# Experts of 96 slots in plain float32, and the first weight unit behind x

**Trace summary.** One profiled execution on the slowest core, in us unless ns is written; L12 is line 12 of the kernel. 1 busy time (PEld: TensorE's weight loads), 2 busy tenths in 40 slices (PEclk: granted clock), 3 DMA queues, 4 the chain that ended last, 5 costly groups with the idle time before them and its releaser, 6 DMA issues.

```text
span 1315.2 us, 18060 instructions
## 1 busy us (share of the span) xinstructions
PE 1282.6 (98%) x7203; PEld 980.4 (75%) x7203; DVE 858.9 (65%) x1003; ACT 709.7 (54%) x866; POOL 40.5 (3%) x59
## 2 busy tenths in 40 slices
PE   8999999999999999999999999999999999999897
PEld 7879999989888788733588888873358888887333
DVE  6976455565576799710499989982049998999100
ACT  7455444445435678600478777870047887787000
POOL 6400000010000000000000000000000000000000
PEclk9999999999999999999999999999999999999999
DMA  9298555644325599999999999999999999999897
GB/s 292 107 309 298 178 180 188 192 160 155 103 96 176 206 350 391 335 381 402 409 410 405 405 409 409 401 390 348 402 409 409 408 403 409 409 402 398 301 406 286
DMA packets 149859, 418.49 MB, mean 318 GB/s; under 512 B 9168, under 2 KB 48776, under 8 KB 149768
## 3 DMA queue, kind: packets, MB, share of 16 engines
q1 hardware_dynamic: 149544, 416.72, 84.0%
q10 hardware_dynamic: 224, 0.54, 0.1%
HBM read 416.19 MB, written 1.05 MB: 317 GB/s over the span
## 4 chain that ended last, share of the span: by engine, by line
PE 86%; DMA 5%; DVE 4%; SPq 3%; ACT 2%; issue 1%; DVEq 0%; ACTq 0%
PE bank L975 23%; PE bank L976 22%; PE bank L977 22%; PE bank L1316 9%; DMA ring<-in_moe_w_gate 3%; SPq L585 2%; PE bank L1409 2%; DMA ring<-in_moe_w_down 1%; PE bank L1078 1%; PE bank L1347 1%; DVE wlo L526 1%; PE bank L1266 1%; ACT whi L520 1%; DMA ring<-in_ev_w_in 1%; PE bank L1439 0%
## 5 line engine op out<-in xcount | busy, mean ns | idle before, releaser
L526 DVE TENSOR_TENSOR wlo<-ring,whi 128x1024 fp32r<-128x1024 f32 x538 | 647.8, 1233 | 136.6 <-ACT whi L520 128.7
L520 ACT ACTIVATE whi<-ring 128x1024 fp32r<-128x1024 f32 x538 | 563.1, 1060 | 182.8 <-PE bank L977 169.7
L975 PE MATMUL bank<-whi,xhi 128*128 128x512 f32 x624 | 248.7, 399 | 4.0 <-DVE wlo L526 3.8
L977 PE MATMUL bank<-whi,xlo 128*128 128x512 f32 x624 | 244.5, 392 | 0.0
L976 PE MATMUL bank<-wlo,xhi 128*128 128x512 f32 x624 | 244.4, 392 | 0.0
L975 PE MATMUL bank<-xhi,whi 128*128 128x256 f32 x608 | 174.3, 287 | 6.8 <-DVE xlo L1480 4.4
L976 PE MATMUL bank<-xlo,whi 128*128 128x256 f32 x608 | 172.7, 284 | 0.0
L977 PE MATMUL bank<-xhi,wlo 128*128 128x256 f32 x608 | 172.6, 284 | 0.0
L1316 PE MATMUL bank<-ring,arena 128*64 128x512 f32 (+1 forms) x768 | 150.3, 546 | 3.1 <-issue 3.1
L975 PE MATMUL bank<-whi,hhi 128*128 128x512 f32 x384 | 150.9, 393 | 1.5 <-DVE wlo L526 1.5
L976 PE MATMUL bank<-wlo,hhi 128*128 128x512 f32 x384 | 149.6, 390 | 0.0
(11 more groups left out here) (252 smaller groups left out, 957.2 us busy)
## 6 DMA issues: line engine op xcount, KB each, us to landing
ring<-in_moe_w_gate SPq DMA_DIRECT2D x112, 1024.0 KB, 14.6
ring<-in_moe_w_up SPq DMA_DIRECT2D x112, 1024.0 KB, 14.1
ring<-in_moe_w_down SPq DMA_DIRECT2D x112, 1024.0 KB, 14.5
ring<-in_od_w_in SPq DMA_DIRECT2D x12, 1024.0 KB, 5.2
ring<-in_ffn_w_gate SPq DMA_DIRECT2D x11, 1024.0 KB, 7.8
ring<-in_ffn_w_up SPq DMA_DIRECT2D x11, 1024.0 KB, 5.3
ring<-in_ffn_w_down SPq DMA_DIRECT2D x11, 1024.0 KB, 4.9
ring<-in_ev_w_in SPq DMA_DIRECT2D x6, 1024.0 KB, 9.7
```

The source lines that it names most:

```text
L520: eng.activation(split_half(whi, u, h), raw_half(u, h), ACT.Copy).then_inc(hi_ready, 1)
L526: eng.tensor_tensor(split_half(wlo, u, h), raw_half(u, h), split_half(whi, u, h).bitcast(F32), ALU.subtract).then_inc(lo_ready, 1)
L975: pe.matmul(dst, lhs[0], rhs[0], start=start, stop=False)
L977: return pe.matmul(dst, lhs[1], rhs[0], start=False, stop=stop)
```

**Starting point.**

| what | value |
|---|---|
| median of 3 runs | 1315.15 us (1313.03 to 1316.81) |
| the profiled execution | 1317.05 us, its span 1315.2 us |
| TensorE busy | 1282.6 us, 98% |
| VectorE busy | 858.9 us, 65% |
| ScalarE busy | 709.7 us, 54% |
| DMA, mean over the span | 318 GB/s, 418.49 MB |
| mean granted TensorE clock | 0.994 |

**Task.**

```python
def swiglu(h, w_gate, w_up, w_down):
    return (jax.nn.silu(h @ w_gate) * (h @ w_up)) @ w_down

def moe_swiglu(h, router_w, router_b, w_gate, w_up, w_down):
    ht = h.reshape(Bn * S, D)
    logits = (ht @ router_w).astype(jnp.float32) + router_b.astype(jnp.float32)
    top_val, top_idx = lax.top_k(logits, TOP_K)
    gates = jax.nn.softmax(top_val, axis=-1)
    combine = jnp.sum(jax.nn.one_hot(top_idx, N_EXPERTS) * gates[..., None], axis=1)
    for e in range(N_EXPERTS):
        out = out + combine[:, e:e + 1] * swiglu(ht, w_gate[e], w_up[e], w_down[e])
    return out

# layer 0
x = x + concat(multiscale_pool(xa), conformer_conv(val, gate)) @ ev_w_out   # from rmsnorm(x) @ ev_w_in
x = x + swiglu(rmsnorm(x), ffn_w_gate, ffn_w_up, ffn_w_down)
# layer 1
x = x + concat(forgetting_attention(q, k, v, log_f), sb * conv3(sc * sx)) @ od_w_out   # from rmsnorm(x) @ od_w_in
x = x + moe_swiglu(rmsnorm(x), router_w, router_b, moe_w_gate, moe_w_up, moe_w_down)
```

**Change tried.** Four of the five full places become a third kind with 96 slots in plain float32. Slots 0 to 63 go through the array as in a half place, slots 64 to 95 in quarters of the array: four 32-column matmuls, each with a quarter of the weight's columns. Nothing is split there, and a ring buffer is free when TensorE has read it. The first place is of the third kind; the next largest expert has the one full place left, and the three after it the third kind. The start is reordered: the small vectors are loaded behind the first weight unit, and ScalarE and VectorE split the first units before the second vector tile is turned. The core of the diff:

```diff
-KINDS = ("full", "half", "full", "full", "half", "full", "full", "half")
-SLOTS = {"full": 128, "half": 64}
+KINDS = ("three", "half", "three", "full", "half", "three", "three", "half")
+SLOTS = {"full": 128, "three": 96, "half": 64}
...
+    rank_kinds = [KINDS[0]] + [kind for kind in SLOTS for i in range(1, NE) if KINDS[i] == kind]
+    PLACED = {kind: KINDS.count(kind) for kind in SLOTS}
...
-            sp.dma_start(drow[0:ND, :], a["conv_dw_w"][0].rearrange("s (k p) -> (s k) p", p=P)).then_inc(vectors_loaded, 16)
-            sp.dma_start(vrow[SCW:NV, :], a["sc_conv_w"][0].rearrange("s (k p) -> (s k) p", p=P)).then_inc(vectors_loaded, 16)
-            for name in SP_ROWS:
-                r, w = rows[name]
-                sp.dma_start(vrow[r:r + w, :], a[name][0].rearrange("(k p) -> k p", p=P)).then_inc(vectors_loaded, 16)
...
+                if u == 0:
+                    for name in SP_ROWS:
+                        r, w = rows[name]
+                        sp.dma_start(vrow[r:r + w, :], a[name][0].rearrange("(k p) -> k p", p=P)).then_inc(vectors_loaded, 16)
+                    sp.dma_start(vrow[SCW:NV, :], a["sc_conv_w"][0].rearrange("s (k p) -> (s k) p", p=P)).then_inc(vectors_loaded, 16)
                 if u == 1:
+                    sp.dma_start(drow[0:ND, :], a["conv_dw_w"][0].rearrange("s (k p) -> (s k) p", p=P)).then_inc(taps_loaded, 16)
...
-                        sp.wait_ge(half_read, holder.reads(n_))
+                        sp.wait_ge(half_read if holder.kind == "half" else three_read, holder.reads(n_))
...
             s.wait_ge(vec_ready, 1)
             gain(0)
-            s.wait_ge(vec_ready, 2)
             splits_to(SPLITS)
...
-            splits_to(2 * MOE + 2)
+            splits_to(2 * MOE)
...
+            def gathered_columns(p):
+                for h in range(2):
+                    s.wait_ge(three_gathered, 2 * p.three + h + 1)
+                    s.activation(xt[:, 4 * h:4 * h + 4, :].rearrange("p k n -> p (k n)"),
+                                 bank[(7, 3)[h]][:, 0:4 * SLOTS["three"]], ACT.Copy).then_inc(three_x, 1)
+
+            def take(p):
+                {"full": gathered_hi, "three": gathered_columns, "half": gathered_copy}[p.kind](p)
+
+            take(places[0])
...
+            def three_expert(p, after_it):
+
+                def hidden_copy(sc):
+                    w = columns[sc][1]
+                    at = w // 2 if sc == NS - 1 else 0
+                    s.wait_ge(three_hidT, 2 * p.step(sc) + (2 if sc == NS - 1 else 1))
+                    s.activation(hT64[:, 0:w // 2], bank[6][:, 0:w // 2], ACT.Copy).then_inc(three_hT, 1)
+                    s.wait_ge(three_hidT, 2 * p.step(sc) + 2)
+                    s.activation(hT32[:, 0:w // 4], bank[6][:, at:at + w // 4], ACT.Copy).then_inc(three_hT, 1)
+
+                for sc in range(NS):
+                    w = columns[sc][1]
+                    s.wait_ge(three_read, p.reads(gate_at[sc] + wide_units(sc)))
+                    if sc >= 1:
+                        s.wait_ge(three_hid, 2 * p.step(sc))
+                    s.activation(act64[:, 0:w // 2], bank[0][:, 0:w // 2], ACT.Silu).then_inc(three_act, 1)
+                    s.activation(act32[:, 0:w // 4], bank[1][:, 0:w // 4], ACT.Silu).then_inc(three_act, 1)
+                    if sc >= 1:
+                        hidden_copy(sc - 1)
+                hidden_copy(NS - 1)
+                if after_it is not None:
+                    take(after_it)
+                if after_it is not None and after_it.kind == "full":
+                    for n_ in range(AHEAD):
+                        split_hi(s, 2 * MOE + n_, after_it)
+                s.wait_ge(three_read, p.reads(PER))
+                s.wait_ge(dispT_ready, 2 * p.turn + 2)
+                s.activation(ys, bank[4][:, :], ACT.Copy, scale=gslot[:, 0:1]).then_inc(three_y, 1)
+                s.activation(y32, bank[5][:, 0:256], ACT.Copy, scale=gslot[:, 1:2]).then_inc(three_y, 1)
...
-            def turn_vectors():
-                pe.wait_ge(vectors_loaded, VECTORS)
-                pe.transpose(bank[7][:, 0:NV], vrow[0:NV, :], ident[0:NV, 0:NV]).then_inc(vec_turned, 1)
-                pe.transpose(bank[6][:, 0:ND], drow[0:ND, :], ident[0:ND, 0:ND]).then_inc(vec_turned, 1)
-
-            turn(0, turn_vectors)
+            turn(0)
+            pe.wait_ge(vectors_loaded, VECTORS)
+            pe.transpose(bank[7][:, 0:NV], vrow[0:NV, :], ident[0:NV, 0:NV]).then_inc(vec_turned, 1)
+            keep_clock(KEEP_GAIN)
...
+            def gather_columns(p):
+
+                n_ = SLOTS["three"]
+                pe.wait_ge(disp_ready, 2 * p.turn + 2)
+                for h in range(2):
+                    for c in range(4):
+                        for t in range(TT):
+                            d = 4 * h + c
+                            mm = pe.matmul(bank[(7, 3)[h]][:, c * n_:(c + 1) * n_], normed[:, t, d * P:(d + 1) * P],
+                                           disp[:, t, 64:64 + n_], start=(t == 0), stop=(t == TT - 1))
+                    mm.then_inc(three_gathered, 1)
...
+            def three_wide(p, at, sc, b, middle=None, taken=False):
+
+                n_, w = wide_units(sc), columns[sc][1]
+                k = DT // n_
+                for g in range(n_):
+                    u = at[sc] + g
+                    if middle is not None and 2 * g == n_:
+                        middle()
+                    if taken and (k * g) % 4 == 0:
+                        pe.wait_ge(three_x, 2 * p.three + k * g // 4 + 1)
+                    pe.wait_ge(loaded[(MOE + u) % RING], p.loads(u))
+                    for r in range(k):
+                        kk = k * g + r
+                        for h in range(2):
+                            pe.matmul(bank[b][64 * h:64 * h + 64, 0:w // 2], xt[:, kk, 0:64],
+                                      view(MOE + u, k)[:, r, w // 2 * h:w // 2 * (h + 1)], start=(kk == 0), stop=(kk == DT - 1))
+                    for r in range(k):
+                        kk = k * g + r
+                        for q in range(4):
+                            mm = pe.matmul(bank[b + 1][32 * q:32 * q + 32, 0:w // 4], xt[:, kk, 64:96],
+                                           view(MOE + u, k)[:, r, w // 4 * q:w // 4 * (q + 1)], start=(kk == 0), stop=(kk == DT - 1))
+                    mm.then_inc(three_read, 1)
...
+            def three_expert(p, after_it):
+
+                def turn_hidden64(sc):
+                    pe.wait_ge(three_hid, 2 * p.step(sc) + 1)
+                    if sc >= 1:
+                        pe.wait_ge(three_hT, 2 * p.step(sc))
+                    for f in range(columns[sc][1] // (2 * P)):
+                        mm = pe.transpose(bank[6][:, f * P:(f + 1) * P], ehid64[:, f * P:(f + 1) * P], ident[:, :])
+                    mm.then_inc(three_hidT, 1)
+
+                def turn_hidden32(sc):
+                    w = columns[sc][1]
+                    at = w // 2 if sc == NS - 1 else 0
+                    pe.wait_ge(three_hid, 2 * p.step(sc) + 2)
+                    if sc < NS - 1:
+                        pe.wait_ge(three_hT, 2 * p.step(sc) + 1)
+                    for f in range(w // (4 * P)):
+                        mm = pe.transpose(bank[6][:, at + f * P:at + (f + 1) * P], ehid32[:, f * P:(f + 1) * P], ident[:, :])
+                    mm.then_inc(three_hidT, 1)
+
+                def down(sc, g):
+                    u, w = down_at[sc] + g, columns[sc][1]
+                    pe.wait_ge(loaded[(MOE + u) % RING], p.loads(u))
+                    for k in range(2):
+                        f, n_ = 2 * g + k, w // (2 * P)
+                        c = f % n_ * P + 64 * (f // n_)
+                        for h in range(2):
+                            pe.matmul(bank[4][64 * h:64 * h + 64, :], hT64[:, c:c + 64],
+                                      view(MOE + u, 2)[:, k, 512 * h:512 * h + 512], start=(sc == 0 and f == 0),
+                                      stop=(sc == NS - 1 and f == w // P - 1))
+                    for k in range(2):
+                        f, n_ = 2 * g + k, w // (4 * P)
+                        c = f % n_ * P + 32 * (f // n_)
+                        for q in range(4):
+                            mm = pe.matmul(bank[5][32 * q:32 * q + 32, 0:256], hT32[:, c:c + 32],
+                                           view(MOE + u, 2)[:, k, 256 * q:256 * q + 256], start=(sc == 0 and f == 0),
+                                           stop=(sc == NS - 1 and f == w // P - 1))
+                    mm.then_inc(three_read, 1)
+
+                three_wide(p, up_at, 0, 2)
+                for sc in range(1, NS):
+                    pe.wait_ge(three_act, 2 * p.step(sc))
+                    three_wide(p, gate_at, sc, 0)
+                    if sc == 1:
+                        pe.wait_ge(three_hid, 2 * p.step(1))
+                        if p.turn:
+                            pe.wait_ge(added, p.turn * 4)
```

(131 more changed lines are left out.)

101 lines of the change are left out of this document (66 added, 35 removed).

**Forecast.** It took TensorE and the loads as both close to their limits where the change acts. Its sum was 1315 - 2.5 - 1.5 - 2 - 4 + 5 = 1310 us, 8 times in 10 between 1288 and 1328.

**Effect.** Run time went up by 2.3%.

The changed kernel takes 1345.91 us (median of 4 runs, 1343.6 to 1347.32) against 1314.09 us before: a ratio of 1.0232, 95% interval 1.0218 to 1.0246. It is 31.8 us slower. The profiled execution took 1343.6 us, its span is 1341.6 us, 26.4 us over the span before.

What follows compares the result with a forecast made beforehand.

Steps and rivals of the forecast that it cites:

- 105 us, if four quarters really run at once: TensorE in a third-kind expert: products take 105 us against about 109 us in a full one, gaining at most 4 us.
- The DMA takes it back: Loads in the third-kind experts: their own floor of 107.7 us an expert takes back TensorE's gain of at most 4 us.
- The strongest way to the other side: Third-kind experts: 32-column matmuls don't keep pace, eight weight loads per group of four; 12 us an expert, 1345 us; slower overall 0.28.
- The later release of ring buffers, 5 us lost: Ring buffers free only when TensorE has read them: two loads less lead into half experts, 5 us lost at the last.
- The start, 2.5 us: Kernel start: four small issues leave the first unit's way, second split no longer waits behind gains and dcol; 2.5 us gained.
- The entries to the experts, 1.5 and 2 us won: Expert entries: first loses splits of gathered tokens and first unit, 1.5 us; two from half to third kind, about 1 each.

**Why the prediction was wrong.**

The prediction forecast 1310 us, a little faster, with a range up to 1328 us; the kernel takes 1345.9 us. The main cause is a cost that stood in no term of the sum: TensorE loses about 0.14 us each time it goes from matmuls with 64 columns of weights to matmuls with 32 or back, and the new kind of expert does so twice in each of its 42 units. Cutting each unit in two, with 84 more changes in each of four experts, the matmuls and loads being the same, took the kernel from 1345.9 to 1391.9 us, 0.137 us for each change. Turning the order round in every other unit, which saves at most 41 changes an expert, took it to 1325.7 us. The Trainium skill says in TensorEngine Tiling (Array Packing), under Key Properties, that a change of tiling mode drains TensorE. This case's trace agrees: the weight loads of the new form start together with its first matmul, where inside a run they start 0.43 us ahead. The price is 0.13 to 0.14 us at each change between the 64-column and the 32-column form. A change of the output bank or of the number of data columns, with the weights kept at 64 columns, costs nothing: 32 records before it take 6.87 and 6.86 us.

**The step that failed: "105 us, if four quarters really run at once" for an expert of the third kind, against 109 us for a full one.** It priced the matmuls of each form and put the changes between the forms at nothing. The condition was true. Without the gaps, a unit's sixteen 32-column records take 0.87 us (a run of 32 in the reordered kernel takes 1.87 us, a run of 16 takes 1.00 us), and its eight 64-column ones twice 0.87 us (a run of eight takes 1.87 us, a run of four 1.00 us): half the work in half the time. What was missing is the seam between the two forms. The evidence came from stretches of one form each: the half expert's window has 64 columns alone, and the router's matmuls stand 32 columns apart, have 8 columns of weights each and are of one form as well. A unit of the third kind takes 2.87 us; without its two gaps it would be 2.60 us, 109 us for 42 units. A unit of a full expert is 12 matmuls at 0.227 us, 2.72 us, 114 us an expert. The forecast had 109 us for it because it counted all 185 matmul records of a window of 40 us as products, and 14 of them are transposes and other small ones. So the comparison of the products was right by its difference, 5 us for the third kind, and the 84 changes, 11.5 us, turned it into a loss of 6.5 us an expert. The three later experts of this kind outlasted the full ones in their places by 6.4, 6.8 and 7.0 us.

**A term that was missing: the scatter.** The forecast priced only the products of the new kind. Its scatter takes 3.6 us on TensorE, a full expert's 2.0 us: 1.6 us more, four times. TensorE also stands idle for 6.2 us at the start of the last half expert, against 3.1 us before, and for 6.3 and 6.4 us in the two kernels with other orders of the same matmuls; with the full kind in all its places it was 2.7 to 3.1 us. Why is open.

**"The DMA takes it back."** The forecast had the loads, 107.7 us an expert, take back what TensorE gains. There was no gain to take back; the loads hid a small part of the loss, behind the first expert: the half expert there began 1.8 us later than before (569.92 against 568.16 us) and was ready at 654.7 us in both traces, as TensorE waited in it 0.6 us for loads and not 1.8 us. Later TensorE set the pace: the last expert of the third kind moved 342 GB/s, the full one in its place 386 GB/s.

**The strongest way to the other side** named the right piece of work, the price of 12 us an expert and 1345 us, with a wrong mechanism: weight loads that can't keep pace with 32-column matmuls. They keep pace at 54 ns a record. The near hit of its time is a coincidence of size, and it would have led to the wrong remedy, fewer 32-column matmuls in place of fewer changes.

**The later release of ring buffers, 5 us lost.** In the kernel before, with each full expert's buffers refilled only after TensorE had read them, it cost 2.6 us (1.002, interval 1.001 to 1.003): right in sign and half in size.

**The start, 2.5 us.** TensorE started its second half unit 2.6 us earlier with the new start alone, as forecast, and the kernel took 1314.0 against 1314.4 us, no measurable change. The forecast took a gain at 16 us of the span for a gain at its end; 0.8 us were left at the first product of the experts. Where the rest goes between them was not isolated.

**The entries to the experts, 1.5 and 2 us won.** They weren't measured alone, but the first was worth more than forecast. The first product of the experts starts at 431.86 us in the changed kernel and at 432.36 us before. From there to the scatter the first expert took 134.5 us and before 133.8 us, 0.7 us more where its products are 6.3 us longer (42 x 2.87 against 42 x 2.72 us), so some 5.6 us came back. Before, TensorE waited 2.3 us for a split at 439.06 us and 0.9 us for two later ones. After the long wait its granted clock was 0.57 from 440 to 444 us, against 1.00 in the changed kernel; in the 13 matmuls from 439.06 to 443.74 us this cost 1.7 us, measured against 0.227 us a matmul. So the first expert of the third kind lost almost nothing, and of the 5.6 us the forecast had 1.5.

As an estimate, the parts add up: 336 changes at 0.137 us are 46 us; the shorter products give back 4 x 5 = 20 us; the scatters cost 4 x 1.6 = 6 us and the idle time at the last half expert 3 us; the first entry gives back 5.6 us. That is 30 us, where the times differ by 31.8 us and the two profiled executions by 26.4 us. Whether the later release costs its 2.6 us in the changed kernel too can't be told from this. Whether the third kind without any changes of width would beat the full kind wasn't tried; halving them left it 11 us behind.

**What to carry to other kernels.**

Where work is cut into matmuls of different tile widths, count the changes of width, not only the columns, and the smaller products (here the scatter) that change with the form: put all matmuls of one width of a unit, or of two units, next to each other, and turn the order round from unit to unit so that the seams are of one width. A rate read in a stretch of one form says nothing on the cost of mixing forms. An engine that is "busy" 100% with no idle time can still lose a tenth of it, so compare start-to-start times of equal runs. Taking work off engines that already deliver in time buys little: of the 422 us taken off VectorE, some 5 us at the first expert's entry came back as time.

**What the runs showed of the hardware.**

- A change between 64-column and 32-column float32 matmuls costs 0.13 to 0.14 us in either direction (2 x 1.00 - 1.87, 2 x 0.57 - 1.00, 2 x 1.00 - 1.87 us), grows with their number (20 us for at most 164 fewer, 46 us for 336 more), and appears in no idle time of the profile.
- The weight loads of a new form start together with its first matmul (469.97 and 470.97 us), and inside a run 0.43 us ahead of theirs. A change of output bank or of data columns at 64 columns of weights costs nothing (6.87 and 6.86 us for 32 records).
- Four 32-column float32 matmuls of 256 columns of data, eight records with eight weight loads, run in 0.43 us, 54 ns a record, as long as the array stays in that form.
- With a full expert's buffers released later, the queue of the loads waited 4.5 us more in total for buffers (478.2 against 473.7 us), and the kernel was 2.6 us longer.
